# Product-key retrieval: the choice of sixteen experts from 100 pair sums and a lookup by smallest absolute difference

## Time and profile before

| | |
|---|---|
| time, median of 3 runs | 3747.01 us (3746.03 to 3750.64) |
| the profiled execution | 3744.02 us, span 3742.3 us |
| granted TensorE clock, mean | 0.975 |
| busy: PE, DVE, ACT, POOL | 94%, 77%, 32%, 32% |
| DMA | 949.45 MB, 254 GB/s mean |
| retrieval loop, VectorE | about 1458 to 1709 us of the span |
| gate stage | about 1709 to 1838 us |
| dense stage | about 1838 us to the end |

### The profile page before, as it was taken

The page is one execution under the profiler, slowest core; times in us unless marked ns, Lnnn a source line. Parts: engine busy times, 40 slices in busy tenths (PEclk is TensorE's granted clock), DMA queues, the critical chain, the costliest instruction groups (busy, mean ns, idle before and its releaser), DMA issues.

```text
span 3742.3 us, 58827 instructions
## 1 busy us (share of the span) xinstructions
PE 3520.8 (94%) x20872; PEld 3100.9 (83%) x20872; DVE 2870.5 (77%) x3712; ACT 1180.3 (32%) x1892; POOL 1180.4 (32%) x1002
## 2 busy tenths in 40 slices
PE   7999999999996989986799999999999999999997
PEld 3688888888884874446799999999999999999996
DVE  2555664665566324999799999999999999999998
ACT  1222322322232212116633333333333333333331
POOL 1444444444442635011132222222222223222221
PEclk9999999999997998998999999999999999999999
DMA  9443333333333523214799999999999999999996
GB/s 387 150 131 120 120 112 131 124 123 126 121 115 140 194 85 112 78 56 147 266 376 368 364 381 371 370 372 368 372 375 369 369 368 375 373 370 365 381 362 255
DMA packets 229355, 949.45 MB, mean 254 GB/s; under 512 B 21866, under 2 KB 63402, under 8 KB 153906
## 3 DMA queue, kind: packets, MB, share of 16 engines
q1 hardware_dynamic: 171682, 541.83, 39.8%
q0 software_dynamic: 55296, 402.68, 27.5%
q10 hardware_dynamic: 2320, 4.23, 0.3%
HBM read 913.92 MB, written 33.62 MB: 253 GB/s over the span
## 4 chain that ended last, share of the span: by engine, by line
DVE 19%; DVEq 18%; issue 7%; ACT 4%; PE 2%; DMA 0%; ACTq 0%; SPq 0%
DVEq L2080 17%; DVE Ub L2078 7%; DVE acc_r L2089 3%; ACT UH L1272 3%; DVE UL L1276 3%; DVE VL L1296 2%; DVE acc_x L2089 2%; DVE GB L2037 1%; DVEq L2057 1%; ACT AHa L1979 1%; ACT coef L1987 0%; ACT coef L1985 0%; DVE AL L2041 0%; DMA VR<-peer_vt 0%; PE PS L1948 0%
## 5 line engine op out<-in xcount | busy, mean ns | idle before, releaser
L1302 PE MATMUL PS<-xh,UH 128*128 128x320 f32 x2048 | 633.7, 309 | 14.2 <-POOL UL L1276 14.2
L1920 PE MATMUL PS<-AL,VH 128*128 128x320 f32 x2048 | 643.2, 314 | 0.0
L1303 PE MATMUL PS<-xl,UH 128*128 128x320 f32 x2048 | 633.9, 310 | 0.0
L1304 PE MATMUL PS<-xh,UL 128*128 128x320 f32 x2048 | 633.9, 310 | 0.0
L1872 POOL DMA_INDIRECT Vb<-peer_v,stage x192 | 238.6, 1243 | 782.4 <-DVE acc_r L2089 515.8
L390 PE MATMUL PS<-hH,WH 128*128 128x512 f32 (+1 forms) x1312 | 479.3, 365 | 2.6 <-POOL WL L842 1.7
L391 PE MATMUL PS<-hL,WH 128*128 128x512 f32 (+1 forms) x1312 | 461.0, 351 | 0.0
L392 PE MATMUL PS<-hH,WL 128*128 128x512 f32 (+1 forms) x1312 | 460.9, 351 | 0.0
L1302 PEld LDWEIGHTS PS<-xh,UH 128*128 128x128 f32 x2048 | 385.6, 188 | 14.3 <-issue 14.3
L1872 POOL DMA_INDIRECT Ub<-peer_u,stage x192 | 218.2, 1137 | 556.6 <-DVE Ub L2078 510.8
L1919 PE MATMUL PS<-AHa,VH 128*128 128x320 f32 x1024 | 326.7, 319 | 70.4 <-DVE AL L2041 53.8
(11 more groups left out here) (339 smaller groups left out, 7221.8 us busy)
## 6 DMA issues: line engine op xcount, KB each, us to landing
UR<-peer_ut SPq DMA_DIRECT2D x128, 1024.0 KB
VR<-peer_vt SPq DMA_DIRECT2D x256, 512.0 KB
AW<-wada SPq DMA_DIRECT2D x128, 512.0 KB, 3.5
WR<-wseq SPq DMA_DIRECT2D x224, 256.0 KB, 2.6
wr<-wmod SPq DMA_DIRECT2D x32, 1024.0 KB, 11.2
gates_dram<-GS SPq DMA_DIRECT2D x10, 2048.0 KB, 9.0
GB<-gates_dram SPq DMA_DIRECT2D x31, 640.0 KB
oR<-wout SPq DMA_DIRECT2D x32, 512.0 KB, 3.3
```

Of the source, the lines that this page charges most:

```text
L1302: pe.matmul(dst, UH[:, j % 2, k, :], xh[:, k, :], start=(k == 0), stop=False)
L1303: pe.matmul(dst, UH[:, j % 2, k, :], xl[:, k, :], start=False, stop=False)
L1304: last = pe.matmul(dst, UL[:, j % 2, k, :], xh[:, k, :], start=False, stop=(k == KT - 1))
L1920: pe.matmul(low, VH[:, slot, j, cols], AL[:, :, b, :], start=False, stop=False)
```

```diff
@@ -77,6 +77,11 @@
 GCHUNKS = DTOK // GT
 GROUNDS = GCHUNKS // 2
 GUNITS = DTOK // GU
+CROWS, CTAIL = 3, 4
+NCAND = CROWS * TOPK + (TOPK - CROWS) * CTAIL
+assert all(b < CTAIL for a in range(CROWS, TOPK) for b in range(TOPK) if (a + 1) * (b + 1) <= TOPK)
+CPOS = CROWS * (TOPK - CTAIL)
+KSCALE = 4.0 * NKEYS
 assert GCHUNKS * GT == DTOK and GUNITS == 8 * GROUNDS
 assert (LT - DT) * NEXP == NS * SUPER and NEXP == NS * XROWS * XSLOTS
 
@@ -1331,8 +1336,8 @@
             qT = carve(0, [P, 2, SEQ])
             sc = carve(1024, [P, LT, 2, NKEYS])
             s2 = carve(2048, [P, LT, 2, NKEYS])
-            cand = carve(3072, [P, LT, TOPK * TOPK])
-            cand2 = carve(4096, [P, LT, TOPK * TOPK])
+            cand = carve(3072, [P, LT, NCAND])
+            cand2 = carve(4096, [P, LT, NCAND])
             oh = carve(3072, [P, 2 * LT, TOPK, TOPK])
             pairs = carve(5120, [P, LT, 3, NEXP])
             vv = carve(6656, [P, 2, LT, TOPK])
@@ -1597,7 +1602,8 @@
                     dense_gelu(act, 0, 0); dense_gelu(act, 0, 1)
                     u_high(act, 0, 3)
                     act.wait_ge(s_prpe, 1)
-                    act.activation(pairT[:], PS[:, 5:8, 0:DTOK], ACT.Copy).then_inc(s_prev, 1)
+                    act.activation(pairT[:, 0:2, :], PS[:, 5:7, 0:DTOK], ACT.Copy, scale=KSCALE)
+                    act.activation(pairT[:, 2, :], PS[:, 7, 0:DTOK], ACT.Copy).then_inc(s_prev, 1)
                     act.wait_ge(s_spill, 16 * LT)
 
                     def weigh(r, j):
@@ -1721,27 +1727,33 @@
                             dve.wait_ge(s_sev, 2 * m + 3 + j)
                             dve.memset(gs, 0.0)
                             top16([(sc[:, t, j, :], s2[:, t, j, :], vv[:, j, t, :], ii[:, j, t, :]) for t in range(LT)])
-                        dve.tensor_tensor(cand.rearrange("p t (a b) -> p t a b", a=TOPK),
-                                          vv[:, 0, :, :].unsqueeze(3).to_broadcast([P, LT, TOPK, TOPK]),
-                                          vv[:, 1, :, :].unsqueeze(2).to_broadcast([P, LT, TOPK, TOPK]), ALU.add)
-                        dve.tensor_copy(iif, ii)
+                        for at0, r0, r1, width in ((0, 0, CROWS, TOPK), (CROWS * TOPK, CROWS, TOPK, CTAIL)):
+                            rows = r1 - r0
+                            dve.tensor_tensor(cand[:, :, at0:at0 + rows * width].rearrange("p t (a b) -> p t a b", a=rows),
+                                              vv[:, 0, :, r0:r1].unsqueeze(3).to_broadcast([P, LT, rows, width]),
+                                              vv[:, 1, :, 0:width].unsqueeze(2).to_broadcast([P, LT, rows, width]), ALU.add)
+                        dve.scalar_tensor_tensor(iif.rearrange("p j t i -> p (j t) i"), ii.rearrange("p j t i -> p (j t) i"), 1.0 / KSCALE,
+                                                 iota16.unsqueeze(1).to_broadcast([P, 2 * LT, TOPK]), ALU.mult, ALU.add)
                         dve.drain()
                         top16([(cand[:, t, :], cand2[:, t, :], tv[:, t, :], tp[:, t, :]) for t in range(LT)])
                         dve.tensor_tensor(gx, tv, tv[:, :, 0:1].to_broadcast([P, LT, TOPK]), ALU.subtract).then_inc(s_top, 1)
 
                         dve.tensor_scalar(flat(ab[:, 0, :, :]), flat(tp), 4, None, ALU.logical_shift_right)
-                        dve.tensor_scalar(flat(ab[:, 1, :, :]), flat(tp), TOPK - 1, None, ALU.bitwise_and)
-                        dve.drain()
-                        dve.tensor_copy(abf, ab)
-                        dve.drain()
-                        dve.tensor_tensor(oh.rearrange("p n k i -> p (n k) i"),
-                                          abf.rearrange("p j t k -> p (j t k)").unsqueeze(2).to_broadcast([P, 2 * LT * TOPK, TOPK]),
-                                          iota16.unsqueeze(1).to_broadcast([P, 2 * LT * TOPK, TOPK]), ALU.is_equal)
-                        dve.drain()
-                        dve.tensor_tensor(oh, oh, iif.rearrange("p j t i -> p (j t) i").unsqueeze(2).to_broadcast([P, 2 * LT, TOPK, TOPK]), ALU.mult)
+                        dve.tensor_scalar(flat(ab[:, 1, :, :]), flat(tp), 2, None, ALU.logical_shift_right)
+                        dve.drain()
+                        first, second_ = flat(abf[:, 0, :, :]), flat(abf[:, 1, :, :])
+                        dve.scalar_tensor_tensor(first, flat(ab[:, 1, :, :]), -float(CPOS // CTAIL), flat(ab[:, 0, :, :]), ALU.add, ALU.max)
+                        dve.drain()
+                        dve.scalar_tensor_tensor(second_, first, -float(TOPK), flat(tp), ALU.mult, ALU.add)
+                        dve.scalar_tensor_tensor(flat(tv), first, -float(CTAIL), flat(tp), ALU.mult, ALU.add)
+                        dve.drain()
+                        dve.scalar_tensor_tensor(second_, flat(tv), -float(CPOS), second_, ALU.add, ALU.max)
+                        dve.drain()
+                        dve.tensor_tensor(oh, iif.rearrange("p j t i -> p (j t) i").unsqueeze(2).to_broadcast([P, 2 * LT, TOPK, TOPK]),
+                                          abf.rearrange("p j t k -> p (j t) k").unsqueeze(3).to_broadcast([P, 2 * LT, TOPK, TOPK]), ALU.subtract)
                         dve.drain()
                         dve.tensor_reduce(pairs[:, :, 0:2, bass.ds(m * TOPK, TOPK)].rearrange("p t j k -> p j t k"),
-                                          oh.rearrange("p (j t) k i -> p j t k i", j=2), AX.X, ALU.add)
+                                          oh.rearrange("p (j t) k i -> p j t k i", j=2), AX.X, ALU.min, apply_absolute_value=True)
                         dve.drain()
                         dve.wait_ge(s_gex, m + 1)
                         dve.tensor_reduce(gs, gx, AX.X, ALU.add)
@@ -1753,12 +1765,12 @@
                     dve.drain().then_inc(s_pairs, 1)
                     dve.scalar_tensor_tensor(ef, pairs[:, DT - 1, 0, :], float(NKEYS), pairs[:, DT - 1, 1, :], ALU.mult, ALU.add)
                     dve.drain()
-                    dve.tensor_copy(eu, ef)
+                    dve.tensor_scalar(eu, ef, KSCALE, None, ALU.mult)
                     dve.drain().then_inc(s_ef, 1)
                     dve.scalar_tensor_tensor(ef, pairs[:, DT, 0, :], float(NKEYS), pairs[:, DT, 1, :], ALU.mult, ALU.add)
                     dve.tensor_copy(gate[:, :, 0:SUPER], pairs[:, DT, 2, :].rearrange("p (n e) -> p n e", e=SUPER))
                     dve.drain()
-                    dve.tensor_copy(eidx[:, :, 0:SUPER], ef.rearrange("p (n e) -> p n e", e=SUPER))
+                    dve.tensor_scalar(eidx[:, :, 0:SUPER], ef.rearrange("p (n e) -> p n e", e=SUPER), KSCALE, None, ALU.mult)
                     dve.wait_ge(s_prev, 1)
 
                     def marks(r, units=8):
```

## The result

The changed kernel takes 3731.27 us (median of 5 runs, 3729.39 to 3733.31), the one before 3748.93 us in runs beside it (3746.03 to 3753.15). The ratio is 0.9957, with a 95% interval of 0.9944 to 0.9971: 17.7 us less, 11 to 21 by the interval. It lies inside the predicted range.

The account below looks back on a forecast made before the run. TensorE's 29.25 us per head was to set the loop's pace, so only the tail counted: 15 us there plus 2 for the meeting with GpSimd made 17 us, giving 3730 us, range 3721 to 3739.

Parts of the forecast that it names:

- TensorE sets the pace of the loop: Retrieval loop: VectorE needs 29.9 us per head, TensorE 29.25; most of the 42 us taken from VectorE becomes waiting.
- The tail, 8.2 + 1.6 + 5.3 us: After the seventh head's second scores: its choice 8.2 us earlier, its lookup 1.6 more, the last head 5.3; 15 us.
- The meeting with GpSimd: Last head: the 6.45 us multiplication's successor may start before GpSimd's subtraction, up to 4 us more; 2 counted.
- The gain reaches the end: Gate and dense stages start on the retrieval's pairs, so the 17 us were expected to reach the kernel's end.
- The fear that the dense stage would meet its loads differently: Strongest opposite case: first dense loads meet gate transfers differently, all gain and more given back, 3757 us; slower 0.05.

## Why the prediction was right

The main cause: the kernel is 17.7 us faster (11 to 21 by the interval) because VectorE finishes the last two of eight heads of the retrieval earlier, and everything behind waits for that. With the new form (100 sums and the new lookup) in the last two heads alone the kernel was 14.8 us faster; with it in the first six alone, 6.1 us.

**TensorE sets the pace of the loop; right.** The forecast was that VectorE needed 29.9 us per head and TensorE 29.25, so that of the 42 us taken from VectorE (5.3 per head) most would become waiting. VectorE's busy time fell by 42.1 us, the idle time in front of its first search rose from 46.9 to 74.1 us, and heads now follow each other after 29.25 us. The loop itself did not get shorter: TensorE's score products span 204.77 us in the kernel before and in the changed one, and VectorE's lateness had only piled up. With the new form in the first six heads alone, the first gate matrix came only 4.3 us earlier in the trace, counted from the last score products: the amount by which VectorE had been late when the second scores of the seventh head came (there at 1644.9 us, searched from 1649.1).

**The tail, 8.2 + 1.6 + 5.3 us; right, by terms.** From a search of 256 (419 ns) and one of 128 (286 ns) the forecast put one of 100 at 257 ns; it took 256. The choice of the seventh head came 8.0 us earlier, counted from TensorE's last score products (forecast 8.2). Its lookup gave 2.6 instead of 1.6: the four small operations cost what was assumed (0.22 to 0.23 us each), but a small multiplication had also waited 1.0 us for GpSimd before, and no longer does. The last head's choice gave 3.8 us (3.7 was its part of the 5.3).

**The meeting with GpSimd; right in kind, with one term missing.** The forecast counted 2 us, half of the 4.2 that the last head's multiplication had lost (6.45 us instead of 2.29), on the ground that its successor might be issued first. It was, and in full: 2.29 us. The new lookup alone shows the same, and with the old form in the last two heads the operation took 6.44 us again. In the whole change GpSimd was also later: its subtraction started 5.4 us after the choice instead of 2.4, as the block of weights that it works on had not landed. What the sum did not have is the return. GpSimd's two subtractions then stood beside other operations of VectorE: the last small multiplication took 2.85 us instead of 1.19, and the first mark of the gate stage 3.93 instead of 0.96. So in the whole change the escape from GpSimd was worth 4.2 us and cost 1.7 and 3.0, about nothing on balance, where 2 had been counted. With the new form in the last two heads alone, and with the new lookup alone, the same escape cost only about 2 us up to the first gate matrix and left about 2.

The Trainium skill states the rule behind it (SBUF — State Buffer, section "SBUF: two separate sides"): VectorE operations with two SBUF inputs and GpSimd operations that read SBUF contend for one shared pair of ports, and the one that starts first holds it to its end. This case's traces agree: 2.29 us where VectorE's operation started first, 6.44 and 6.45 us where it started 0.8 us after GpSimd's.

**The gain reaches the end; right within the noise.** At the first gate matrix, counted from the last score products, the trace shows 15.4 us; the times show 17.7, with an interval that holds both. As the measured terms add up to 15.4, it is in part luck that 17.7 lies so close to the 17 forecast. With the new form in the last two heads alone, in the first six alone, and with the new lookup alone, the two were 12.1 and 14.8, 4.3 and 6.1, 9.0 and 9.0 us. The fear that the dense stage would meet its loads differently and give the gain back did not come true: in the trace after, VectorE's last full addition to the dense output starts 15.2 us earlier than in the trace before (3638.9 us instead of 3654.1). The two traced spans differ by less, 10.8 us (3742.3 and 3731.5): in the 60 us behind these additions TensorE's granted clock was 0.86 of full speed after and 0.94 before. With the new form in the last two heads alone the traced span was 11.9 us shorter, so this loss does not follow the size of the gain; what set the clock there is not shown. Whether the 2 us between trace and time are more than noise stays open: single runs of the kernel before spread over 10.6 us (3743.8 to 3754.4).

## What to carry to other kernels

Where two engines feed each other in a loop with near-equal periods (29.9 and 29.25 us here), work taken from the slower one pays only up to the other's period, plus its full worth in the iterations behind the last input: here 15.4 us of 42 at the first gate matrix, and 17.7 in the measured time. Count the tail by itself, from the last input to the release of the next stage. And where a second engine contends for something that is held for a whole instruction, an operation that escapes is not yet a gain: look at what is issued next, since the contender's work may then stand beside that. Here 4.2 us of escape cost 4.6 us in the whole change and about 2 with the new lookup alone.

## What the runs showed of the hardware

Beside GpSimd's subtractions around the last two heads, only VectorE's operations with two tensor inputs were held; searches and reductions kept their length, and no copy or conversion fell beside one. The reduction over 2048 elements in the kernel before ran from 1704.72 us, inside GpSimd's 1697.32 to 1708.91, and took its usual 2.29 us; with the new form in the last two heads a combination of two 128-element tiles, 0.29 us elsewhere, took 4.20 us beside it. The hold works both ways: two subtractions of GpSimd took 9.0 us (4.50 each) where no such operation of VectorE was running when they started, but 10.29 us where VectorE's 2.29 us operation had started 0.85 us ahead of the first.

That the minimum of absolute values over the innermost sixteen costs what the plain sum did (2.29 us for 2048 elements), and the subtraction with both inputs broadcast what the multiplication with one did, could not be read from the kernel before; both did.
